# A two-layer decoder trunk: S5 output sums laid between the steps of the DeltaNet inverses, GLU blocks moved behind the products with the inverse

**Profile.** The page is one execution under the profiler, slowest core; times in us unless marked ns, Lnnn a source line. Parts: engine busy times, 40 slices in busy tenths (PEclk is TensorE's granted clock), DMA queues, the critical chain, the costliest instruction groups (busy, mean ns, idle before and its releaser), DMA issues.

```text
span 1376.4 us, 18845 instructions
## 1 busy us (share of the span) xinstructions
PE 1318.1 (96%) x7511; PEld 1098.4 (80%) x7511; DVE 710.2 (52%) x796; ACT 504.4 (37%) x590; POOL 137.5 (10%) x225
## 2 busy tenths in 40 slices
PE   5899999899899999999999999999999999999997
PEld 3588888898778888888787888887778888888886
DVE  3789867476756633446636243345563333333353
ACT  6344642353422221222323276455432232222232
POOL 6007986000000000000000000000000000000000
PEclk9999999999899999999998999999999999999999
DMA  9484553306267642357422320211233323433122
GB/s 316 141 153 154 178 137 82 94 19 227 62 218 240 222 137 84 108 151 233 149 78 90 117 67 31 85 47 54 73 97 106 92 69 92 115 104 108 58 80 77
DMA packets 201547, 163.25 MB, mean 119 GB/s; under 512 B 25422, under 2 KB 191531, under 8 KB 199435
## 3 DMA queue, kind: packets, MB, share of 16 engines
q1 hardware_dynamic: 198256, 136.24, 34.3%
q0 software_dynamic: 2720, 25.99, 5.2%
q10 hardware_dynamic: 506, 0.12, 0.1%
HBM read 157.21 MB, written 4.19 MB: 117 GB/s over the span
## 4 chain that ended last, share of the span: by engine, by line
PE 88%; DVE 4%; ACT 2%; issue 2%; SPq 2%; DMA 1%; DVEq 0%; ACTq 0%
PE banks L487 26%; PE banks L489 25%; PE banks L488 25%; PE banks L783 2%; PE banks L1135 1%; PE banks L1108 1%; DMA ada_first<-in_ada_w_dram 1%; PE banks L493 1%; SPq L374 1%; PE banks L1126 1%; PE banks L1125 1%; SPq L348 1%; PE banks L831 1%; PE banks L773 1%; PE banks L705 0%
## 5 line engine op out<-in xcount | busy, mean ns | idle before, releaser
L487 PE MATMUL banks<-hn_hi,whi 128*128 128x512 f32 x992 | 393.4, 397 | 11.0 <-DVE hn_lo L1778 7.4
L489 PE MATMUL banks<-hn_hi,wlo 128*128 128x512 f32 x992 | 389.6, 393 | 0.0
L488 PE MATMUL banks<-hn_lo,whi 128*128 128x512 f32 x992 | 389.5, 393 | 0.0
L1756 DVE TENSOR_TENSOR wlo<-raw,whi 128x2048 fp32r<-128x2048 f32 (+3 forms) x110 | 234.0, 2129 | 124.3 <-ACT whi L1319 60.0
L1319 ACT ACTIVATE whi<-raw 128x2048 fp32r<-128x2048 f32 (+1 forms) x66 | 123.1, 1865 | 315.0 <-PE banks L489 314.8
L487 PEld LDWEIGHTS banks<-hn_hi,whi 128*128 128x128 f32 x992 | 188.7, 190 | 51.3 <-issue 11.7
L489 PEld LDWEIGHTS banks<-hn_hi,wlo 128*128 128x128 f32 x992 | 188.2, 190 | 39.8
L488 PEld LDWEIGHTS banks<-hn_lo,whi 128*128 128x128 f32 x992 | 188.9, 190 | 38.3
L487 PE MATMUL banks<-ff_hi,whi 128*128 128x512 f32 x416 | 165.7, 398 | 2.4 <-DVE ada_acc L2174 1.6
L489 PE MATMUL banks<-ff_hi,wlo 128*128 128x512 f32 x416 | 162.2, 390 | 0.0
L488 PE MATMUL banks<-ff_lo,whi 128*128 128x512 f32 x416 | 162.1, 390 | 0.0
(11 more groups left out here) (450 smaller groups left out, 1638.5 us busy)
## 6 DMA issues: line engine op xcount, KB each, us to landing
raw<-in_ffn_w_in_dram SPq DMA_DIRECT2D x88, 512.0 KB, 4.6
ada_in<-in_ada_w_dram POOLq DMA_DIRECT2D x16, 1536.0 KB, 6.3
ada_in<-in_ada_w_dram SPq DMA_DIRECT2D x24, 512.0 KB, 4.3
raw<-in_ffn_w_out_dram SPq DMA_DIRECT2D x32, 384.0 KB, 3.8
raw<-in_sb_w_in_dram SPq DMA_DIRECT2D x24, 512.0 KB, 4.1
raw<-in_hy_w_in_dram SPq DMA_DIRECT2D x20, 512.0 KB, 6.0
raw<-in_ffn_w_out_dram SPq DMA_DIRECT2D x32, 320.0 KB, 3.3
ada_first<-in_ada_w_dram SPq DMA_DIRECT2D x8, 1024.0 KB, 15.1
```

Source lines behind the costliest of these rows:

```text
L487: pe.matmul(o, lh, rh, start=first, stop=False)
L488: pe.matmul(o, lh, rl, start=False, stop=False)
L489: return pe.matmul(o, ll, rh, start=False, stop=last)
L1756: TTO(wlo[s][:, 0:width], raw[s][:, 0:width], whi[s][:, 0:width].bitcast(F32), SUB)\
```

**Starting point.**

- time, median of 3 (lowest to highest): 1383.79 us (1382.9 to 1386.55)
- profiled execution: time, span: 1378.0 us, 1376.4 us
- mean granted clock of TensorE: 0.98 of full speed
- PE busy: 1318.1 us (96%)
- DVE busy: 710.2 us (52%)
- ACT busy: 504.4 us (37%)
- POOL busy: 137.5 us (10%)
- chain that ended last, share of PE: 88%

**Computes.**

```python
def even_mixer(h, ...):
    proj = h @ w_in                                   # q, k, v, z, b, a, u
    ...
    o = gated_delta_rule_chunked(q, k, v, g, beta)    # 512 tokens, chunks of 64, 4 heads of 128
    o = rms_norm(o, head_norm_w) * silu(z)
    y_s5 = s5_layer(u, ...)
    return concatenate([o, y_s5]) @ w_out

def gated_delta_rule_chunked(...):
    lower = where(strict, einsum('bhnid,bhnjd->bhnij', k_beta, k) * decay, 0.0)
    lhs = lower + eye(CHUNK)
    sol = triangular_solve(lhs, rhs, lower=True, unit_diagonal=True)
    u, w = sol[..., :dv], sol[..., dv:]
    ...
    def step(state, inp):                             # in order over the chunks
        v_new = ui - w_i @ state
        o = qd_i @ state + attn_i @ v_new
        state = state * sd + kd_i^T @ v_new

def s5_layer(u, ...):
    ...                                               # associative scan over time
    y = Re(C x) + D * u                               # "S5 output sums" below
    y = gelu(y)
    return y * sigmoid(y @ glu_w + glu_b)             # "GLU blocks" below
```

**Modification.**

- The S5 output sums leave the ring. They use banks 0 to 3. They are cut into eight groups (`s5_outputs(r)`), one behind each of the stages from d2 to xt. The attention products `at` move behind the first group.
- The 64x64 tiles of the inverse (Da, DaT, Db, DbT, X, XT, Z) move to other addresses in SBUF, where they no longer overlap the S5 operands.
- The four GLU blocks move from between z1 and xc1 to behind u and w, ahead of the scan over the tiles. The eight `mod_column` products move from x1 to behind z2.
- On DVE: masking into DaT comes from POOL. The emptying of u and w comes from ACT. Tiles 2 to 7 of the modulation are spread over the stages of the inverse. The split of the first half of the GLU weights comes ahead of emptying u and w, that of the second half and of the GLU input behind it. The low parts of the S5 result (`mixed_lo`) lie inside the scan behind tile 1, and the splits `lo(12)` and `lo(13)` of the output weights behind tile 2.
- On ACT: the S5 banks are copied behind the copies of xt, and a table load is written out ahead of the wait for the S5 rows.

The semaphores p_sum and p_done become s5_sum and s5_copied.

```diff
-GDN_STAGES = [("gr",), ("kt", "vt"), ("lt",), ("at",), ("y",), ("l",),
-              ("d2", "d2t"), ("x1",), ("d4", "d4t"), ("x2",), ("d8t",), ("x3",), ("xt",),
+GDN_STAGES = [("gr",), ("kt", "vt"), ("lt",), ("l",),
+              ("d2", "d2t"), ("at",), ("x1",), ("d4", "d4t"), ("x2",), ("d8t",), ("x3",), ("xt",),
...
# SP: stores of the S5 rows
+            sp.wait_ge(s5_copied, 8)
             for i in range(SC):
-                if i == 0:
-                    for q in range(4):
-                        wait_drained(sp, "y", q)
...
# PE
             for hd in range(NH):
                 mul("lt", hd, ck, ck)
-            for hd in range(NH):
-                mul("at", hd, ck, cq)
-            pe.wait_ge(scan_done, 1)
...
-            for r in range(8):
+            def s5_outputs(r):
+                if r == 0:
+                    pe.wait_ge(scan_done, 1)
+                    pe.wait_ge(m_done, 16 * (SC - 1))
+                    pe.wait_ge(block_free, B_Z + 4)
...
                 mul_pair("d2", hd, DaT, Da)
                 mul_pair("d2t", hd, Da, DaT)
+            s5_outputs(0)
+            for hd in range(NH):
+                mul("at", hd, ck, cq)
+            s5_outputs(1)
             for hd in range(NH):
...
                 mul_pair("x1", hd, DbT, X)
-                for k in range(2 * hd, 2 * hd + 2):
-                    last = mod_column(3, 4, k, ada0_acc[0])
-            last.then_inc(mod_sum, 1)
+            s5_outputs(2)
...
+            s5_outputs(7)
             for lv in range(2):
...
-                if lv == 1:
-                    pe.wait_ge(ys_done, 1)
-                    pe.wait_ge(mod_done, 3)
-                    four_blocks(10, B_GLU, ys_hi, ys_lo, k_tiles=4)
...
+            pe.wait_ge(s5_copied, 8)
+            pe.wait_ge(ada_used, 24)
+            for k in range(KT):
+                last = mod_column(3, 4, k, ada0_acc[0])
+            last.then_inc(mod_sum, 1)
             for hd in range(NH):
                 wait_drained(pe, "z2", hd)
...
                 mul("w", hd, rk_tok, XTF)
+
+            pe.wait_ge(ys_done, 1)
+            pe.wait_ge(mod_done, 3)
+            four_blocks(10, B_GLU, ys_hi, ys_lo, k_tiles=4)
             for c_ in range(TT):
...
-                        pe.wait_ge(block_free, B_OUT0)
+                        pe.wait_ge(block_free, B_GLU + hd + 1)
...
# ACT
+            (drains of d2, d2t, d4, d8t and xt, moved up)
+            for n in range(4):
+                act.wait_ge(s5_sum, 5 + n)
+                act.activation(u_pair[...], bank[n]..., ACT.Copy).then_inc(s5_copied, 1)
             hi(10, 0, 1024)
             hi(11, 1, 1024)
-            (copies of y, then the drains of d2 to xt)
+            act.preload_act_table(ACT.Gelu_apprx_tanh)
...
+            act.wait_ge(gdn_done, GDN_AT[("xtc2", NH - 1)] + 1)
             hi(12, 0)
             hi(13, 1)
-            for hd in range(NH):
-                drain_scaled("u", hd, vn, k_gain)
-                drain("w", hd, wT)
...
# DVE
-            for t in range(2, 4):
-                ada0_tile(4, t)
+            lt_drained(0)
+            lt_drained(1)
+            lower_turned(0)
+            lt_drained(2)
+            lower_turned(1)
+            lt_drained(3)
+            lower_turned(2)
+            l_drained(0)
+            lower_turned(3)
+            for hd in range(1, NH):
+                l_drained(hd)
...
             onto("x2", X, ADD)
+            ada0_tile(4, 2)
             onto("x3", X, ADD)
+            ada0_tile(4, 3)
             masked(0)
+            ada0_tile(4, 4)
             onto("xc0", X, SUB)
+            ada0_tile(4, 5)
             onto("xtc0", XT, SUB)
+            masked(1)
+            ada0_tile(4, 6)
+            onto("xc1", X, SUB)
+            ada0_tile(4, 7)
...
+            mod_parts(2, 4, 1)
+            lo(10, 0, 1024)
+            for hd in range(NH):
+                src, free = product("u", hd)
+                TTO(vn[:, hd, :, :], src, bc(k_gain[:, hd, :], P), MUL).then_inc(free, 1)
+                src, free = product("w", hd)
+                dve.tensor_copy(wT[:, hd, :, :], src).then_inc(free, 1)
+            lo(11, 1, 1024)
             dve.wait_ge(ys_hi_done, 1)
             TTO(ys_lo[:, :, :], ..., SUB).then_inc(ys_done, 1)
...
-            lo(12, 0)
-            lo(13, 1)
-            for r in range(4):
+            def mixed_lo(r):
                 dve.wait_ge(glu_hi, r + 1)
                 TTO(perm(ys_lo[:, r, :]), y_s5[:, r, :, :], perm(ys_hi[:, r, :].bitcast(F32)), SUB)\
                     .then_inc(mix_s5, 1)
             for c_ in range(TT):
...
+                if c_ == 1:
+                    for r in range(4):
+                        mixed_lo(r)
+                if c_ == 2:
+                    lo(12, 0)
+                    lo(13, 1)
...
# POOL
-                for n, rows in enumerate((slice(0, 64), slice(64, P))):
-                    pool.tensor_tensor(DaT[rows, hd, :, :], LT[rows, hd, :, rows], ...)
```

More of the change, by code:

```diff
@@ L149, in diagonal @@
             return at(name, offset, [P, NH, TT, 64])
-        Da, DaT, Db, DbT, X = (diagonal(n, o) for n, o in (("Da", 120), ("DaT", 104), ("Db", 136),
-                                                           ("DbT", 144), ("X", 128)))
-        XT, Z = diagonal("XT", 108), diagonal("Z", 136)
+        Da, DaT, Db, DbT, X = (diagonal(n, o) for n, o in (("Da", 20), ("DaT", 28), ("Db", 36),
+                                                           ("DbT", 44), ("X", 52)))
+        XT, Z = diagonal("XT", 60), diagonal("Z", 36)
         XTF, vn, wT = gdn("XTF", 120), gdn("vn", 104), gdn("wT", 144)
@@ L263, in trunk @@
             "m_zeroed", "taps_summed", "taps_ready", "m_ready"))
-        u_out, u_in, p_sum, p_done, scan_done = (sem(n) for n in (
-            "u_stored", "u_rows_loaded", "chunk_inputs_summed", "chunk_inputs_ready",
+        u_out, u_in, s5_sum, s5_copied, scan_done = (sem(n) for n in (
+            "u_stored", "u_rows_loaded", "s5_banks_summed", "s5_banks_copied",
             "states_ready"))
-        y_out, y_in, skip_in, skip_done = (sem(n) for n in (
+        y_out, y_in, skip_in, skis5_copied = (sem(n) for n in (
             "y_stored", "y_loaded", "s5_skip_loaded", "s5_skip_added"))
@@ L405, in _ @@
             sp.wait_ge(k_done, 8)
-            sp.wait_ge(skip_done, 1)
+            sp.wait_ge(skis5_copied, 1)
             for j in range(1, SC):
@@ L424, in _ @@
                              y_dram[:, t * P:(t + 1) * P, :].rearrange("i p c -> p i c")).then_inc(y_in, 16)
+            sp.wait_ge(gdn_done, GDN_AT[("d8t", NH - 1)] + 1)
             for s in range(2):
@@ L697, in _ @@
                                              u_rows[:, 2 * i + par, :], start=True, stop=True)
-                    last.then_inc(p_sum, 1)
+                    last.then_inc(s5_sum, 1)
             def squares_summed(w_, heads):
@@ L715, in taps @@
                 pe.wait_ge(both_done, 1)
-                pe.wait_ge(p_done, 4)
+                pe.wait_ge(s5_copied, 4)
                 pe.wait_ge(block_free, B_QKV + 6)
@@ L812, in _ @@
                 mul("lt", hd, ck, ck)
-            for hd in range(NH):
-                mul("at", hd, ck, cq)
-            pe.wait_ge(scan_done, 1)
[L817 to L825, removed]
-            for r in range(8):
+            def s5_outputs(r):
[3 more added lines that the diff above has]
+                    pe.wait_ge(block_free, B_Z + 4)
                 wide = 2 if r < 7 else 1
-                for o, rows, i, g in lanes(r):
+                lanes = [(bank[n][:, r * NC:], slice(64 * (n % 2), 64 * (n % 2) + 64), 8 * (n // 2) + r)
+                         for n in range(4)]
+                for n, (o, rows, i) in enumerate(lanes):
+                    g = 2 * i + n % 2
                     pe.matmul(o[:, 0:wide * NC], m_in[:, g, :],
                               u_rows[:, g:g + wide, :].rearrange("p a c -> p (a c)"), start=True, stop=False)
-                for o, rows, i, g in lanes(r):
+                for o, rows, i in lanes:
                     pe.matmul(o[:, 0:wide * NC].rearrange("p (a c) -> p a c", c=NC)[:, :, 1:NC],
@@ L841, in _ @@
                     if r == 7:
-                        last.then_inc(gdn_done, 1)
+                        last.then_inc(s5_sum, 1)
             for hd in range(NH):
@@ L855, in _ @@
                 mul_pair("x1", hd, DbT, X)
-                if hd == 0:
-                    pe.wait_ge(block_free, B_Z + 4)
-                    pe.wait_ge(ada_used, 24)
-                for k in range(2 * hd, 2 * hd + 2):
-                    last = mod_column(3, 4, k, ada0_acc[0])
-            last.then_inc(mod_sum, 1)
+            s5_outputs(2)
             for hd in range(NH):
@@ L865, in _ @@
                 mul_pair("d4t", hd, Db, DbT)
+            s5_outputs(3)
             for hd in range(NH):
@@ L869, in _ @@
                 mul_pair("x2", hd, DaT, X)
+            s5_outputs(4)
             for hd in range(NH):
@@ L872, in _ @@
```

(101 more changed lines are left out.)

**Estimate beforehand.** The prediction took PE to bound the stretch, with only idle time able to move; 0.5 + 2 + 0.8 + 3.2 + 3.6 - 4 gave about 6 us more, 1390 us, in a range of 1379 to 1396.

**Effect.** The kernel now needs 1.0% more time.

The changed kernel took 1397.52 us (median of 4, 1394.04 to 1399.47), the kernel before 1383.35 us in the same comparison (median of 4, 1381.64 to 1386.55). The ratio is 1.0105, with a 95% interval of 1.0076 to 1.0134: slower by 14 us, where 6 were forecast.

The account below looks back on a forecast made before the run.

Parts of the forecast that it names:

- 3.2 and 3.6 us: Inside the scan: DVE's four low parts behind tile 1 cost 3.2 us, two weight splits behind tile 2 cost 3.6 us.
- 4 us were forecast: Ahead of the GLU blocks: PE waits some 4 us while DVE empties the last w, splits weights and makes ys_lo.
- at the head of the scan 0.8: At the head of the scan: the last sigmoid frees its bank 0.8 us late.
- the forecast of 2.8 us more: Ahead of the GLU blocks and the scan: 2 us more waiting for DVE, 0.8 us for the last sigmoid's bank.
- only its idle time can move: In the stretch touched: PE is busy nearly throughout with the same products, so only idle time, not busy time, can change.
- 3.5 were forecast: Ahead of the end of u and w: 4 us gained through earlier emptying of lt and S5 groups, 0.5 us lost.
- 6.8 were: Inside the scan: added idle time from DVE's low parts, 3.2 us, and weight splits, 3.6 us.
- The gain of 4 us from the S5 groups: From lt through x3: DVE empties lt some 2 us sooner and S5 groups hide x3's gap, 4 us saved.
- the gap of 1.74 us in x3: Inside x3: 1.74 us of PE idle time that the S5 groups would hide.
- the 0.5 us given: From z0 to xtc1: no filler left, GLU blocks gone and DVE's modulation tiles between stages, 0.5 us lost.
- The other side of the forecast: S5 groups and early GLU input save 6 us more ahead of the scan, less lost inside: 1378 us; no separate chance.

**Why the prediction was wrong.**

The main cause is this: the change puts fixed pieces of VectorE's work in front of results that TensorE waits for, in three places, and TensorE pays for a wait about one and a half times on average, because it drops to half clock and runs its next products slowly. The three waits measured 4.12, 2.90 and 2.71 us, and the slow products in the GLU blocks and the scan behind them cost 5.6 us more. Less the shorter waits that the kernel before had ahead of the GLU blocks and of the scan, that makes 14.0 of the 17.9 us by which the stretch grew, from the first product of lt to the turning of the DeltaNet result o_n. With VectorE's work inside the scan left out and the GLU input split earlier, together, the kernel took 1382.43 us against 1381.29 for the kernel before, a ratio of 1.0012, where the whole change had 1.0105.

- **Direction and place were right.** The forecast was slower, by 6 us, mostly inside the scan. With the GLU blocks and VectorE's low parts and splits moved alone, the kernel before became 0.64% slower (1390.19 us against 1380.49), with waits of 2.90 and 3.13 us inside the scan.
- **The waits were sized well.** For the two pieces inside the scan 3.2 and 3.6 us were forecast; the waits measured 2.90 and 2.71. Ahead of the GLU blocks 4 us were forecast and 4.12 measured; at the head of the scan 0.8 and 0.87. Ahead of the GLU blocks and of the scan together the forecast of 2.8 us more met 3.0.
- **The step that failed is the statement that "only its idle time can move", since the products are the same.** The same products were busy for 111.40 us instead of 101.26 in the stretch concerned, 10.1 us that no term of the sum held. Idle time rose by 7.7 us, near the forecast 6, and that is partly luck: ahead of the end of u and w it fell by 0.9 us where 3.5 were forecast, and inside the scan it grew by 5.6 where 6.8 were. Removing the extra work from the scan gave back 5.61 us of waits and 3.0 us of slow products with them; splitting the GLU input earlier gave back the wait and 2.6 us of slow GLU products. With products that nobody reads put into the wait ahead of the GLU blocks these took 11.2 us instead of 13.5, although the wait itself was as long, so the slowness follows TensorE's own lack of work. The trace of the kernel before already showed the two speeds: eight products at the start of u took 2.07 us and eight at the end of w 1.06, and the granted clock was 0.88 in that stretch. The forecast did not use this as a price, though it stood there behind small products and short waits and not behind a long one.
- **The gain of 4 us from the S5 groups did not come.** Up to the first product of xc0, with the modulation products counted out, 54.92 - 2.16 = 52.8 us before stand against 51.35 after, a gain of 1.4. The groups do hide the gap of 1.74 us in x3. But nothing is left behind lt to fill four waits of 0.46 to 1.25 us (2.8 us together), and d2 ran partly at half clock, 1.05 us for 16 products against 0.63.
- **The stages from xc0 to u, without the GLU blocks among them, lost more than the 0.5 us given.** Without the GLU blocks and the modulation products they took 27.72 - 11.96 = 15.8 us before and 21.24 - 2.42 = 18.8 after: 3.0 us. The short waits there grew from 1.2 to 2.6 us in all, and xtc2 took 3.6 instead of 2.4 us at half clock. The products of u and w that follow took 9.98 instead of 8.54 us. Part of this comes with the move of the GLU blocks: in the kernel before with that move alone these stages took 16.8 us, and u and w 9.44 at a clock of 0.75. How the rest is shared among VectorE's modulation tiles, the S5 groups and the modulation products that now stand just ahead of xtc2 was not separated.
- **The other side of the forecast**, S5 groups that hide more than the trace calls idle, ending at 1378 us, did not occur. With the work inside the scan left out and the GLU input split earlier, the stretch is still 1.5 us longer than before.

A page of the Trainium skill bears on the failed step: "TensorE: Matmul & The Clock Gate", section "HAM oscillation — how this bites in real kernels", describes a kernel that waits for data between groups of products, falls to half rate in each wait and begins each group slowly, and counts half of the slow time as the loss. The traces here agree in the main, though the waits are on VectorE: products behind waits of 2.71 to 4.12 us ran at half clock and took about twice as long, and filling a wait with products took that away. They differ in one point: behind the wait of 2.90 us the first products still ran at full clock, and those at half clock began 0.8 us behind the end of the wait.

The sizes above come from one profile each, and the two profiled executions lie 19.8 us apart where the medians lie 14.2 us apart. The shares are therefore better known than the sum. By the measured ratios, 1.0105 and 1.0012, the two edits together gave back 12.8 of 14.5 us.

**What to carry to other kernels.**

- Where an engine is bound by a recurrence, another engine's free time inside it is no free place: look at whether the piece stands between a result and the next one that needs it. Here 4.1 and 4.5 us of VectorE's work cost 8.6 us. In the kernel before they stood beside the products of u and w, were done before the scan began, and no wait of TensorE ended on them. Whether they would still fit there in the changed kernel, where VectorE also empties u and w, was not tried.
- Price a new wait of TensorE with the products that follow it. Look in the trace for the same shape at two durations; the difference, times what runs before the clock is back, belongs in the sum. Here it was 3.0 us on 5.6 us of waits and 2.6 on 4.1. Take it as an average: single waits of about 3 us cost between 0.2 and 2.9 us more.
- Small independent products between the steps of a chain bring only what the chain's waits were worth, 1.4 us here. They also delay what hangs on their own result: the high part of the S5 rows was made at 282 us instead of 260.

**What the runs showed of the hardware.**

- The granted clock fell behind waits as short as 2.71 us, with dense products on both sides. The slow products began either at once or, behind the wait of 2.90 us in the changed kernel, 0.8 us after it. The clock also fell where no wait was longer than 1.25 us, in d2 and again ahead of xtc2, among small 64x64 products and short waits; ahead of xtc2 stand also 16 modulation products of one column. In the kernel with both edits the clock was 0.92 up to the end of u and w and 1.00 from there on.
- A filled wait kept the clock up: behind 15 products in the wait ahead of them the GLU blocks took 11.2 us, and 13.5 without.
- The length of a wait alone did not give its price. From the start of the scan's last eight products to the turning of o_n the kernel before, without a wait ahead, took 6.38 us. Behind a wait of 2.71 us (the changed kernel) it took 7.82, behind 3.32 us 8.18 (GLU input split earlier) and 9.23 (two waits filled), and behind 3.13 us (the kernel before with the GLU blocks moved) only 6.60. What else sets the price is open.
- Speeding up TensorE ahead of a fixed piece of VectorE's work was partly lost in the next wait. With the wait ahead of them filled, the scan's products on tile 2 and what follows up to the last wait took 3.84 us instead of 5.47, and that wait was 3.32 us instead of 2.71.
- On VectorE the split of 1024 columns took 1.22 us after and 1.87 (3.73 for two) before, while GpSimd worked beside it in the kernel before. No run isolated this, so the cause is open.
